# The beginning of the first feed-forward: the input block in two loads, the norm's sums among later products, the third chunk's down slices at its end

## The chip, the cores and the metric

The kernel runs on the 8 cores of one Trainium2 chip, one program on all of them, each with its own part of the sequence. The metric is the device time in microseconds of the slowest core. Engines are called PE (TensorE, matrix products), ACT (ScalarE), DVE (VectorE), POOL (GpSimd) and SP (SyncE, here the queue that issues every load).

## The reference

One layer of an encoder: a half-step feed-forward, attention, and a second half-step feed-forward. The change touches the first feed-forward alone:

```python
def rms_norm(x, g):
    y = xf * lax.rsqrt(jnp.mean(xf * xf, axis=-1, keepdims=True) + RMS_EPS)
    return (y * g.astype(jnp.float32)).astype(x.dtype)

def swiglu(x, w_gate, w_up, w_down):
    return (jax.nn.silu(x @ w_gate) * (x @ w_up)) @ w_down

h = x + 0.5 * rms_norm(swiglu(rms_norm(x, ff1_pre_g), ff1_w_gate, ff1_w_up, ff1_w_down), ff1_post_g)
```

All inputs are fp32, the model width is 1024 and the hidden width 2816.

## The kernel before

Each core holds 1024 columns of x, transposed: 8 row blocks of 128 partitions, in two column tiles of 512. The hidden width is worked off in 22 chunks of 128. To keep fp32 accuracy, every operand is split into a high part (ACT, a rounding copy) and a fine part (DVE, the difference), and each product is three matmuls (`split3`: high x high, high x fine, fine x high; lines L872 to L874).

A chunk's gate and up products are 2 x 2 block products (weights A11, A12 for the gate, A21, A22 for the up part; input blocks B11, B12, B21, B22, the second digit being the column tile). Chunks 0 and 1 do them directly, 96 matmuls each: `chunk_0` and `chunk_1` on PE, with `first_high` and `first_low` for their weights. From chunk 2 (`FIRST`) on, a Strassen-like scheme with sums S1 to S4 of the weights (POOL, `op_add`) and T1 to T4 of the inputs needs 7 products of 12 matmuls. Four of them leave a bank that is copied into `hidden` by ACT (`copy_out`: g0, u1, g1, u0), and S2, S3, S4 write on into a bank only after its copy. `PROGRAM` is PE's order of a chunk: the seven products, and the numbers 0 to 3, which are four slices of the down product (12 matmuls each) of the two chunks before. A down slice needs the hidden parts of these chunks (`hidden_hi` on ACT, `hidden_lo` on DVE), its weights (`down_high`, `down_low`) and a bank that DVE's `add_down` has emptied into y.

The pre-norm is not applied to x but to the products: its squares are summed by ACT (`row_square`, eight of them), DVE spreads them on diagonals (`row_diagonals`), PE sums them with a matrix of ones (`input_sums`, L907 and L909), ACT forms the root (`input_root`) and then loads the table of Silu. Chunk by chunk follow: gate times root (DVE, `first_gate` or `gate_sum`), Silu (ACT, `gate_silu`), times root (POOL, `scale_silu`), times up part (DVE, `first_hide` or `hide`), and the split into `hidden_r`.

Nothing is scheduled at run time: each engine works through a list written out by hand, in order, and semaphores make it wait. `product_done` counts products: 2 and 3 are chunk 0's gate and up half, 4 to 7 are chunk 1's A11, A12, A21, A22. SP's list is in order too: a load whose condition is not met holds all behind it. Order lists by name: `SECOND_ORDER` for chunk 2's weight splits, `FIRST_COPIES` for the copies of chunks 0 and 1, `ADD_ORDER` for POOL's sums.

Before the change PE did chunk 0, the gate half of chunk 1, the norm's sums, the up half of chunk 1, and then chunk 2 by `PROGRAM`: A12, A11, A22, slice 0, S1, S2, slice 1, S4, S3, slices 2 and 3.

Of the kernel before, what the change touches and what calls it, by code (L numbers as in the profile page):

```python
# [42 lines left out]
NB = SLOTS // P  # L43
NT, TT = 2, 512
KC = D_MODEL // P
FF_ITERS = D_FF // P // 2
KH = KC // 2
# [130 lines left out]
OPS = list(PRODUCT)  # L178

PROGRAM = ["A12", "A11", "A22", 0, "S1", "S2", 1, "S4", "S3", 2, 3]  # L180
SECOND_ORDER = ["A11", "S1", "A12", "S2", "S4", "S3", "A22"]
HIGH_ORDER = ["A11", "A12", "A22", "S1", "S2", "S4", "S3"]
LOW_ORDER = ["A11", "A22", "S1", "A12", "S2", "S4", "S3"]
FIRST_COPIES = ["g0", "g1", "u0", "u1"]
# [14 lines left out]
    return FIRST_SPLITS.index((c, op)) + 1  # L199


def product_n(c, op):

    return FIRST_PRODUCTS + len(OPS) * (c - FIRST) + [o for o in PROGRAM if o in OPS].index(op) + 1


def high_n(c, op):
# [14 lines left out]
def copy_n(c, part):  # L222

    return len(COPY_ORDER) * c + (COPY_ORDER if c >= FIRST else FIRST_COPIES).index(part) + 1
# [75 lines left out]
def build_program(nc):  # L300
# [25 lines left out]
    with ctx:  # L326
# [134 lines left out]
        def sem(name):  # L461
            return ctx.enter_context(nc.semaphore(name))
# [9 lines left out]
        setup_v, lam_prod, in_sums, lam_exp, zeroed = (  # L472
            sem(n) for n in ("setup_v", "lam_prod", "in_sums", "lam_exp", "zeroed"))

        ones_ready, diag_ready, x_scaled, t_added, op_hi_x, op_lo_x = (
            sem(n) for n in ("ones_ready", "diag_ready", "x_scaled", "t_added", "op_hi_x", "op_lo_x"))
        a11_in, a21_in, a12_in, a22_in = (sem(n) for n in ("a11_in", "a21_in", "a12_in", "a22_in"))
        wd_in = [sem("wd_in0"), sem("wd_in1")]
        op_added, op_hi_ready, op_ready, wd_hi, wd_ready, product_done, copied, combined = (
# [199 lines left out]
        def _(sp):  # L679
# [57 lines left out]
            def load_x(k):  # L737
                sp.dma_start(x_raw[:, k, :], xT[k, :, :]).then_inc(x_in[k], 16)
# [31 lines left out]
                    sp.dma_start(flat(vadd), past_v[pair + 1, :, :]).then_inc(vadd_in, 16)  # L770

            load_a11(0)
            load_x(0)
            sp.dma_start(gains[:], gains_d).then_inc(gains_in, 16)
            load_a21(0)
            sp.wait_ge(a11_in, 16)
            load_x(1)
# [99 lines left out]
        def _(pe):  # L877
# [33 lines left out]
            def first_slice(c, part, op, row, k):  # L911

                hi_w, lo_w = first_parts(c, op)
                for t in range(NT):
                    if c and (row, k) == (0, 0):
                        pe.wait_ge(copied, copy_n(c - 1, f"{part}{t}"))
                    hi, lo = x_operand(f"B{row + 1}{t + 1}", k)
                    last = split3(pe, ps[:, FIRST_BANK[f"{part}{t}"], :], hi_w[:, k, :], lo_w[:, k, :], hi, lo,
                                  start=(row, k) == (0, 0), stop=(row, k) == (1, KH - 1))
                return last  # L920

            def chunk_0():
                for k in range(KH):
                    pe.wait_ge(op_lo_x, X_SPLIT_N["B12", k])
                    for part, op in (("g", "A11"), ("u", "A21")):
                        if k == 0:
                            pe.wait_ge(op_ready, first_n(0, op))
                        last = first_slice(0, part, op, 0, k)
                last.then_inc(product_done, 1)
                for part, op in (("g", "A12"), ("u", "A22")):  # L930
                    pe.wait_ge(op_ready, first_n(0, op))
                    for k in range(KH):
                        if part == "g":
                            pe.wait_ge(op_lo_x, X_SPLIT_N["B22", k])
                        last = first_slice(0, part, op, 1, k)
                    last.then_inc(product_done, 1)

            def chunk_1():
                for part, ops in (("g", ("A11", "A12")), ("u", ("A21", "A22"))):
                    for row, op in enumerate(ops):  # L940
                        pe.wait_ge(op_ready, first_n(1, op))
                        for k in range(KH):
                            last = first_slice(1, part, op, row, k)
                        last.then_inc(product_done, 1)
                    if part == "g":
                        input_sums()

            def down_slice(c, i):

# [302 lines left out]
            chunk_0()  # L1252
            chunk_1()
            for c in range(FIRST, HIDDEN):
                for item in PROGRAM:
                    if item in OPS:
                        product(c, item)
                    else:
                        down_slice(c, item)
# [100 lines left out]
        def _(act):  # L1360
# [17 lines left out]
            def input_hi(block, j):  # L1378

                hi = x_operand(block, j)[0]  # L1380
                if block[0] == "T":
                    act.wait_ge(t_added, X_ADD_N[block, j])
                    if block != "T1":
                        act.wait_ge(sq_ready, 2 * int(block[1]) - 2)
                    act.activation(hi, x_fp32(block, j), ACT.Copy).then_inc(op_hi_x, 1)
                else:
                    k = x_slice(block, j)
                    act.wait_ge(x_in[k], 16)
                    act.activation(hi, x_fp32(block, j), ACT.Copy, scale=pre_gain(k)).then_inc(op_hi_x, 1)

            def first_high(c, op):
# [29 lines left out]
            def copy_out(c, part):  # L1421

                op = {"g0": "A11", "u1": "S1", "g1": "S2", "u0": "S3"}[part]
                act.wait_ge(product_done, product_n(c, op))
                act.activation(h_part(c, part), ps[:, PRODUCT[op][0], :], ACT.Copy).then_inc(copied, 1)  # L1425

# [61 lines left out]
            def chunk(c):  # L1488
                n = c + 1
                more = n < HIDDEN  # L1490
                if c == 2:
                    down_high(2, 0)
                down_high(c, 1)
                copy_out(c, "g0")
                if more:
# [23 lines left out]
            def first_chunks():  # L1519
# [20 lines left out]
                for n, block in enumerate(("T2", "T3", "T4")):  # L1540
                    row_square(2 * n)
                    row_square(2 * n + 1)
                    if n == 1:
                        for part in FIRST_COPIES[2:]:
                            first_copy(0, part)
                    if n == 2:
                        row_square(6)
                        row_square(7)
                    for j in range(KH):
                        input_hi(block, j)  # L1550
                act.wait_ge(in_sums, 1)
                act.activation(lame[:], bank_pairs[1][:, 0, 0:2], ACT.Exp).then_inc(lam_exp, 1)
                input_root()
                act.preload_act_table_set(SILU)
                act.wait_ge(sq_ready, NB)
                for part in FIRST_COPIES[:2]:
                    first_copy(1, part)
                gate_silu(0, 0)
                gate_silu(0, 1)
                for op in SECOND_ORDER[:4]:  # L1560
                    op_high(2, op)
                gate_silu(1, 0)
                hidden_hi(0, 0)
                gate_silu(1, 1)
                hidden_hi(0, 1)
                op_high(2, "S4")
                op_high(2, "S3")
                for part in FIRST_COPIES[2:]:
                    first_copy(1, part)
                op_high(2, "A22")  # L1570
                for t in range(NT):
                    hidden_hi(1, t)

            act.preload_act_table_set(LN_EXP)
            first_chunks()
            for c in range(FIRST, HIDDEN):
                chunk(c)
            act.preload_act_table_set(LN_EXP)
            for step in ACT_BRIDGE:
# [238 lines left out]
        def _(dve):  # L1818
# [164 lines left out]
            def chunk(c):  # L1983
                n = c + 1
                more = n < HIDDEN
                if c > 2:
                    add_down(c - 1, 3)
                gate_sum(c, 0)
                if more:
                    op_low(n, "A11")  # L1990
                if c == FIRST:
                    down_low(c, 0)
                down_low(c, 1)
                add_down(c, 0)
                if more:
# [18 lines left out]
                    hidden_lo(c, t)  # L2014
                if more:
                    op_low(n, "S3")

            def setup():

# [36 lines left out]
            for j in range(KH):  # L2056
                for block in ("T3", "T2", "T4"):
                    input_add(block, j)
            for block in ("T1", "T2"):
                for j in range(KH):  # L2060
                    input_lo(block, j)
            row_diagonals()
            for block in ("T3", "T4"):
                for j in range(KH):
                    input_lo(block, j)
            first_gate(0, 0)
            first_gate(0, 1)
            for op in SECOND_ORDER[:4]:
                op_low(2, op)
            first_gate(1, 0)  # L2070
            first_hide(0, 0)
            first_gate(1, 1)
            first_hide(0, 1)
            op_low(2, "S4")
            for t in range(NT):
                hidden_lo(0, t)
            op_low(2, "S3")
            op_low(2, "A22")
            for t in range(NT):
                first_hide(1, t)  # L2080
            for t in range(NT):
                hidden_lo(1, t)
            for c in range(FIRST, HIDDEN):
                chunk(c)
                if c == 3:
                    setup()
# [341 lines left out]
        def _(pool):  # L2428
# [26 lines left out]
                pool.tensor_tensor(g, g, rstd[:, tile(t)], ALU.mult).then_inc(scaled_silu, 1)  # L2455

            pool.memset(ones[:], 1.0).then_inc(ones_ready, 1)
            for op in ADD_ORDER[:3]:
                op_add(2, op)
            for t in range(NT):  # L2460
                scale_silu(0, t)
            for t in range(NT):
                scale_silu(1, t)
            op_add(2, "S3")
            for c in range(FIRST, HIDDEN):
                more = c + 1 < HIDDEN
                scale_silu(c, 0)
# [215 lines left out]
```

## Time and profile before

| what | us |
|---|---|
| median of 3 runs | 1174.46 (1173.55 to 1241.8) |
| the profiled execution | 1174.28 |
| span of its slowest core (5) | 1172.5 |
| spans of its other cores | 1166.3 to 1171.9 |
| PE busy | 1122.6 (96% of the span) |
| DVE, ACT, POOL busy | 673.2, 424.5, 260.7 |

The profile is that of core 5. Times in it count from the span's start. A matmul's length in the timeline is that of one alone; back to back they start about every 0.23 us. In the waits, "A <- B: t, n, longest" says that A was idle t us in n places until B ended. The granted clock is 1.00 at 2.4 GHz and 0.50 at 1.2 GHz.

### The profile page before, as it was taken

Reading aid. Unit: us, or ns where it says so; the run is one execution under the profiler, and the core shown is the slowest. Engines: PE = TensorE matmul, PEld = TensorE weight load, DVE = VectorE, ACT = ScalarE, POOL = GpSimd, SP = SyncE. Lnnn points to the kernel's source line nnn. Section 1 sums busy time; section 2 is a strip of 40 time slices with the busy share of each in tenths; the row PEclk is TensorE's granted clock in tenths of the full one; section 3 lists DMA queues with packets and bytes.
Section 4 is the critical chain, followed back from the end, with each engine's and each line's share of the span. In section 5 each row is a group of like instructions: output and inputs, shape, how many; then the busy total and the mean of one; then the engine's idle time right before and its main releaser. Section 6 shows DMA issues by size and latency. Waiting matters only on the chain. (4 is left out here: it accounts for less than half of the span.)

```text
span 1172.5 us, 15625 instructions; the slowest of 8 cores (1166.3 to 1172.5 us)
## 1 busy us (share of the span) xinstructions
PE 1122.6 (96%) x6130; PEld 967.6 (83%) x6130; DVE 673.2 (57%) x1002; ACT 424.5 (36%) x752; POOL 260.7 (22%) x182
## 2 busy tenths in 40 slices
PE   6889999999999999999999999989999999989996
PEld 5668888888888888888888777778999888889996
DVE  6766666666666666666666489666656544331102
ACT  6843333333333333333333255635554422220001
POOL 0132232323222232222322000322332312000001
PEclk9989999999999999999999999989999999899998
DMA  8411221221111211211112351421211211989940
GB/s 256 142 54 54 54 55 54 55 55 54 49 51 54 55 54 54 52 44 57 51 44 52 78 163 51 124 62 43 88 37 47 86 43 32 311 256 320 295 127 19
DMA packets 48393, 106.54 MB, mean 91 GB/s; under 512 B 5696, under 2 KB 18496, under 8 KB 48192
## 3 DMA queue, kind: packets, MB, share of 16 engines
q1 hardware_dynamic: 48320, 105.54, 30.5%
q8 instruction: 49, 0.80, 0.3%
q14 instruction: 24, 0.20, 0.1%
HBM read 103.39 MB, written 2.13 MB: 90 GB/s over the span
## 5 line engine op out<-in xcount | busy, mean ns | idle before, releaser
L872 PE MATMUL ps<-operands_a,op_hi 128*128 128x512 f32 x352 | 137.9, 392 | 11.3 <-DVE b L1861 11.3
L1832 DVE TENSOR_TENSOR op_lo<-op_sum,op_hi 128x512 fp32r<-128x512 f32 x118 | 90.7, 781 | 97.3 <-POOL op_sum L2449 96.1
L874 PE MATMUL ps<-operands_a,op_lo 128*128 128x512 f32 x352 | 137.4, 390 | 0.0
L873 PE MATMUL ps<-operands_a,op_hi 128*128 128x512 f32 x352 | 137.4, 390 | 0.0
L872 PE MATMUL ps<-hidden_r,wdh 128*128 128x512 f32 x320 | 125.6, 392 | 3.2 <-DVE wdl L1867 3.2
L2455 POOL TENSOR_TENSOR hidden<-hidden,rstd 128x512 f32<-128x512 f32 x44 | 68.8, 1565 | 262.4 <-ACT hidden L1470 262.4
L873 PE MATMUL ps<-hidden_r,wdh 128*128 128x512 f32 x320 | 125.4, 392 | 0.0
L874 PE MATMUL ps<-hidden_r,wdl 128*128 128x512 f32 x320 | 125.4, 392 | 0.0
L1979 DVE TENSOR_TENSOR y<-ps,y 128x1024 f32<-128x1024 f32 x72 | 87.7, 1218 | 52.8 <-PE ps L874 52.8
L1425 ACT ACTIVATE hidden<-ps 128x512 f32<-128x512 f32 x80 | 47.9, 598 | 162.1 <-PE ps L874 160.7
L1066 PE MATMUL ps<-x,wh 128*128 128x512 f32 (+1 forms) x320 | 98.5, 381 | 0.2 <-POOL wl L2479 0.2
L872 PE MATMUL ps<-operands_b,op_hi 128*128 128x512 f32 x240 | 93.5, 390 | 2.3 <-DVE op_lo L1832 2.3
L873 PE MATMUL ps<-operands_b,op_hi 128*128 128x512 f32 x240 | 93.4, 389 | 0.0
L874 PE MATMUL ps<-operands_b,op_lo 128*128 128x512 f32 x240 | 93.4, 389 | 0.0
L872 PEld LDWEIGHTS ps<-operands_a,op_hi 128*128 128x128 f32 x352 | 66.5, 189 | 25.1 <-DVE b L1861 11.3
L1224 PE MATMUL ps<-ym,w 128*128 128x132 f32 x704 | 79.9, 276 | 2.4 <-DVE ym L2388 2.3
L1224 PEld LDWEIGHTS ps<-ym,w 128*128 128x128 f32 x704 | 79.4, 190 | 2.8 <-issue 2.5
L1414 ACT ACTIVATE op_hi<-op_sum 128x512 fp32r<-128x512 f32 x118 | 73.7, 625 | 14.3 <-POOL op_sum L2449 7.7
L873 PEld LDWEIGHTS ps<-operands_a,op_hi 128*128 128x128 f32 x352 | 66.5, 189 | 13.8
L874 PEld LDWEIGHTS ps<-operands_a,op_lo 128*128 128x128 f32 x352 | 66.4, 189 | 13.9
L872 PEld LDWEIGHTS ps<-hidden_r,wdh 128*128 128x128 f32 x320 | 60.6, 189 | 16.2 <-issue 3.6
L2479 POOL TENSOR_TENSOR wl<-raw,wh 128x1024 fp32r<-128x1024 f32 x20 | 48.6, 2434 | 111.5 <-ACT wh L1365 111.5
(280 smaller groups left out, 2288.0 us busy)
## 6 DMA issues: line engine op xcount, KB each, us to landing
w<-wg SPq DMA_DIRECT2D x22, 512.0 KB, 8.5
w<-wu SPq DMA_DIRECT2D x22, 512.0 KB, 8.9
w<-wd SPq DMA_DIRECT2D x22, 512.0 KB, 5.9
wd_raw<-wd SPq DMA_DIRECT2D x80, 128.0 KB, 2.3
a_raw<-wg SPq DMA_DIRECT2D x22, 256.0 KB, 4.5
a_raw<-wu SPq DMA_DIRECT2D x22, 256.0 KB, 5.1
op_sum<-wg SPq DMA_DIRECT2D x20, 256.0 KB, 4.2
op_sum<-wu SPq DMA_DIRECT2D x20, 256.0 KB, 2.7
```

What stands on the lines that cost most here:

```text
L872: pe.matmul(out, wa, xa, start=start, stop=False, skip_group_check=True)
L873: pe.matmul(out, wa, xb, start=False, stop=False, skip_group_check=True)
L874: return pe.matmul(out, wb, xa, start=False, stop=stop, skip_group_check=True)
L1066: last = pe.matmul(out, lhsT, rhs, start=(k, n) == todo[0], stop=(k, n) == todo[-1])
L1224: last = pe.matmul(ps[:, gate_bank(c) + j, 0:MQ], w2[:, slot, k, :], ym[:, k, :], start=k == 0, stop=k == KC - 1)
L1414: act.activation(op_hi[:, op_slot(op), :, :], op_fp32(c, op), ACT.Copy).then_inc(op_hi_ready, 1)
L1425: act.activation(h_part(c, part), ps[:, PRODUCT[op][0], :], ACT.Copy).then_inc(copied, 1)
L1832: dve.tensor_tensor(op_lo[:, op_slot(op), :, :], op_fp32(c, op), op_hi[:, op_slot(op), :, :].bitcast(F32), ALU.subtract).then_inc(op_ready, 1)
L1979: dve.tensor_tensor(tiles2(y[:, d, :]), bank, tiles2(y[:, d, :]), ALU.add).then_inc(y_done, 1)
L2455: pool.tensor_tensor(g, g, rstd[:, tile(t)], ALU.mult).then_inc(scaled_silu, 1)
L2479: pool.tensor_tensor(wl[:, slot, :, :], raw[:, slot, :, :], wh[:, slot, :, :].bitcast(F32), ALU.subtract).then_inc(mix_ready, 1)
```

## The change

- SP loads the first row block of x in two halves (column tiles 0 and 1, the second with a semaphore of its own, `x0_second`), behind the gains; A21 of chunk 0 comes after them. PE waits in chunk 0's first row for the fine part of each tile by itself, no longer for the second tile's before both.
- The norm's sums stand on PE between A21 and A22 of chunk 1's up half. On ACT the root and the Silu table come after chunk 1's gate copies and four more weight splits of chunk 2. T4's splits come after the root, the silus and the copies, on ACT and DVE.
- Chunk 2 has an order of its own, `FIRST_PROGRAM`: A11, A12, S1, S2, S4, S3, A22, and then all four down slices. ACT and DVE have a `chunk_first` for it; its down weights are split before it. POOL sums S3 ahead of the silus' scaling. From chunk 3 on all is as before.

The diff, cut where lines only move with their list:

```diff
+FIRST_PROGRAM = ["A11", "A12", "S1", "S2", "S4", "S3", "A22", 0, 1, 2, 3]
-SECOND_ORDER = ["A11", "S1", "A12", "S2", "S4", "S3", "A22"]
+SECOND_ORDER = ["A11", "S1", "S2", "S4", "A12", "S3", "A22"]
...
+def program(c):
+    return PROGRAM if c > FIRST else FIRST_PROGRAM
...
             load_a11(0)
-            load_x(0)
             sp.dma_start(gains[:], gains_d).then_inc(gains_in, 16)
+            sp.dma_start(x_raw[:, 0, tile(0)], xT[0, :, tile(0)]).then_inc(x_in[0], 16)
+            sp.dma_start(x_raw[:, 0, tile(1)], xT[0, :, tile(1)]).then_inc(x0_second, 16)
             load_a21(0)
...
+                    if c == 0 and part == "g" and row == 0:
+                        pe.wait_ge(op_lo_x, X_SPLIT_N[f"B1{t + 1}", k])
...
             def chunk_0():
                 for k in range(KH):
-                    pe.wait_ge(op_lo_x, X_SPLIT_N["B12", k])
...
-                    if part == "g":
-                        input_sums()
+                        if op == "A21":
+                            input_sums()
...
-                for item in PROGRAM:
+                for item in program(c):
...
-                    act.wait_ge(x_in[k], 16)
+                    if (block, j) == ("B12", 0):
+                        act.wait_ge(x0_second, 16)
+                    else:
+                        act.wait_ge(x_in[k], 16)
...
             def copy_out(c, part):
+                if c == FIRST and part == "u1":
+                    act.wait_ge(op_ready, low_n(c, "A22"))
...

-                    if n == 2:
-                        row_square(6)
-                        row_square(7)
-                    for j in range(KH):
-                        input_hi(block, j)
+                    if n < 2:
+                        for j in range(KH):
+                            input_hi(block, j)
+                row_square(6)
+                row_square(7)
+                op_high(2, "A11")
+                act.wait_ge(sq_ready, NB)
+                for part in FIRST_COPIES[:2]:
+                    first_copy(1, part)
+                for op in SECOND_ORDER[1:5]:
+                    op_high(2, op)
                 act.wait_ge(in_sums, 1)
                 act.activation(lame[:], bank_pairs[1][:, 0, 0:2], ACT.Exp).then_inc(lam_exp, 1)
                 input_root()
                 act.preload_act_table_set(SILU)
-                act.wait_ge(sq_ready, NB)
-                for part in FIRST_COPIES[:2]:
-                    first_copy(1, part)
-                gate_silu(0, 0)
-                gate_silu(0, 1)
-                for op in SECOND_ORDER[:4]:
-                    op_high(2, op)
-                gate_silu(1, 0)
-                hidden_hi(0, 0)
-                gate_silu(1, 1)
-                hidden_hi(0, 1)
-                op_high(2, "S4")
-                op_high(2, "S3")
+                for t in range(NT):
+                    gate_silu(0, t)
                 for part in FIRST_COPIES[2:]:
                     first_copy(1, part)
+                op_high(2, "S3")
                 op_high(2, "A22")
                 for t in range(NT):
+                    gate_silu(1, t)
+                for j in range(KH):
+                    input_hi("T4", j)
+                for t in range(NT):
+                    hidden_hi(0, t)
+                for q in range(2):
+                    down_high(2, q)
+                for t in range(NT):
                     hidden_hi(1, t)
+
+            def chunk_first():
+                c, n = FIRST, FIRST + 1
+                copy_out(c, "g0")
+                op_high(n, "A11")
+                op_high(n, "A12")
+                gate_silu(c, 0)
+                for part in ("u1", "g1"):
+                    copy_out(c, part)
+                gate_silu(c, 1)
+                copy_out(c, "u0")
+                for op in ("A22", "S1", "S2", "S4"):
+                    op_high(n, op)
+                for t in range(NT):
+                    hidden_hi(c, t)
+                down_high(n, 0)
+                op_high(n, "S3")
...
+            def chunk_first():
+                c, n = FIRST, FIRST + 1
+                gate_sum(c, 0)
+                op_low(n, "A11")
+                gate_sum(c, 1)
+                up_sums(c)
+                add_down(c, 0)
+                op_low(n, "A22")
+                op_low(n, "S1")
+                add_down(c, 1)
+                op_low(n, "A12")
+                op_low(n, "S2")
+                add_down(c, 2)
+                op_low(n, "S4")
+                for t in range(NT):
+                    hide(c, t)
+                for t in range(NT):
+                    hidden_lo(c, t)
+                down_low(n, 0)
+                op_low(n, "S3")
...
-            for block in ("T1", "T2"):
+            for block in ("T1", "T2", "T3"):
                 for j in range(KH):
                     input_lo(block, j)
             row_diagonals()
-            for block in ("T3", "T4"):
-                for j in range(KH):
-                    input_lo(block, j)
-            first_gate(0, 0)
-            first_gate(0, 1)
-            for op in SECOND_ORDER[:4]:
+            for op in SECOND_ORDER[:5]:
                 op_low(2, op)
-            first_gate(1, 0)
-            first_hide(0, 0)
-            first_gate(1, 1)
-            first_hide(0, 1)
-            op_low(2, "S4")
             for t in range(NT):
-                hidden_lo(0, t)
+                first_gate(0, t)
+            for t in range(NT):
+                first_gate(1, t)
             op_low(2, "S3")
             op_low(2, "A22")
             for t in range(NT):
+                first_hide(0, t)
+            for j in range(KH):
+                input_lo("T4", j)
+            for t in range(NT):
+                hidden_lo(0, t)
+            for t in range(NT):
                 first_hide(1, t)
+            for q in range(2):
+                down_low(2, q)
             for t in range(NT):
                 hidden_lo(1, t)
...
-            for op in ADD_ORDER[:3]:
+            for op in ADD_ORDER:
                 op_add(2, op)
             for t in range(NT):
                 scale_silu(0, t)
             for t in range(NT):
                 scale_silu(1, t)
-            op_add(2, "S3")
```

## Rows read from the trace of the kernel before

**Rows 1.** The page, part 2: busy tenths of PE in 40 equal slices.
```profile
PE   6889999999999999999999999989999999989996
```

**Rows 2.** PE's waits, 0 to 150 us: who waited for whom, total, times, longest.
```profile
PE ps L872 <- DVE b L1861: 11.3, 1, 11.3
PE ps L907 <- DVE rstd L1925: 3.2, 1, 3.2
PE ps L872 <- DVE wdl L1867: 3.2, 1, 3.2
PE ps L872 <- DVE op_lo L1832: 2.3, 1, 2.3
```

**Rows 3.** Windows: length, busy time by engine, granted clock, DMA share, GB/s.
```profile
49.60:53.40 3.80, 3.78 (x7) 1.47 (x7) 3.80 (x7) 0.40 (x1) 0.00 (x0) 0.56 0.00 0
...
72.30:75.30 3.00, 2.96 (x12) 2.17 (x12) 2.48 (x4) 2.38 (x5) 0.00 (x0) 1.00 0.29 96
...
78.50:83.80 5.30, 5.26 (x12) 4.13 (x13) 1.58 (x1) 0.00 (x0) 1.03 (x1) 0.50 0.00 0
```

**Rows 4.** PE's timeline: start, length, line, operation, output from inputs.
```profile
46.02 0.39 PE L874 MATMUL ps<-operands_a,op_lo 128*128 128x512 f32 x1
...
53.39 0.52 PE L872 MATMUL ps<-operands_a,op_hi 128*128 128x512 f32 x1
...
103.06 0.39 PE L872 MATMUL ps<-operands_a,op_hi 128*128 128x512 f32 x1
...
132.97 0.39 PE L872 MATMUL ps<-operands_a,op_hi 128*128 128x512 f32 x1
...
689.06 1.02 PE L1006 MATMUL ps<-sq,ones 128*128 128x512 f32 x2
```

**Rows 5.** The timeline of all engines, the first 11 us.
```profile
2.11 0.43 SPq L699 DMA_DIRECT2D a_raw<-wu  x1
...
8.48 0.63 ACT L1394 ACTIVATE op_hi<-a_raw 128x512 fp32r<-128x512 f32 x1 [3.27 <-DMA a_raw<-wu]
...
9.84 0.75 DVE L1861 SCALAR_TENSOR_TENSOR operands_a<-x_raw,gains_sb,operands_a 128x512 fp32r<-128x512 f32 x1
...
10.51 0.75 DVE L1861 SCALAR_TENSOR_TENSOR b<-x_raw,gains_sb,b 128x512 fp32r<-128x512 f32 x1
```

**Rows 6.** ACT's timeline, 47 to 75 us.
```profile
47.82 2.18 ACT L1385 ACTIVATE operands_b<-sums_b 128x512 fp32r<-128x512 f32 x4
...
55.70 1.28 ACT L1554 ACT_TABLE_LOAD   x1
...
72.92 1.23 ACT L1475 ACTIVATE hidden_r<-hidden 128x512 fp32r<-128x512 f32 x2 [1.44 <-DVE hidden L1940]
74.06 1.13 ACT L1480 ACTIVATE wdh<-wd_raw 128x512 fp32r<-128x512 f32 x2
```

**Rows 7.** DVE's timeline, 47 to 86 us.
```profile
47.95 1.52 DVE L1925 TENSOR_TENSOR rstd<-eye,row_sums 128x1024 f32<-128x1024 f32 x1 [4.38 <-ACT hidden L1371]
...
60.44 1.78 DVE L1832 TENSOR_TENSOR op_lo<-op_sum,op_hi 128x512 fp32r<-128x512 f32 x1
...
65.16 1.77 DVE L1940 TENSOR_TENSOR hidden<-hidden 128x512 f32<-128x512 f32 x1
...
72.21 1.28 DVE L1940 TENSOR_TENSOR hidden<-hidden 128x512 f32<-128x512 f32 x2
...
84.04 1.23 DVE L1981 COPY y<-ps 128x1024 f32<-128x1024 f32 x1 [3.96 <-PE ps L874]
```

**Rows 8.** POOL's timeline: chunk 1's two silus scaled, a weight sum.
```profile
64.77 3.31 POOL L2455 TENSOR_TENSOR hidden<-hidden,rstd 128x512 f32<-128x512 f32 x2 [3.10 <-ACT hidden L1470]
...
87.07 1.29 POOL L2449 TENSOR_TENSOR op_sum<-a_raw,op_sum 128x512 f32<-128x512 f32 x1 [7.54 <-PE ps L874]
```

**Rows 9.** The page, part 6: loads by line, count, size, us to landing.
```profile
op_sum<-wg SPq DMA_DIRECT2D x20, 256.0 KB, 4.2
op_sum<-wu SPq DMA_DIRECT2D x20, 256.0 KB, 2.7
```

More of the change, by code:

```diff
@@ L199, in first_n @@
     return FIRST_SPLITS.index((c, op)) + 1
+def program(c):
+    return PROGRAM if c > FIRST else FIRST_PROGRAM
 def product_n(c, op):
-    return FIRST_PRODUCTS + len(OPS) * (c - FIRST) + [o for o in PROGRAM if o in OPS].index(op) + 1
+    return FIRST_PRODUCTS + len(OPS) * (c - FIRST) + [o for o in program(c) if o in OPS].index(op) + 1
 def high_n(c, op):
@@ L473, in build_program @@
             sem(n) for n in ("setup_v", "lam_prod", "in_sums", "lam_exp", "zeroed"))
-        ones_ready, diag_ready, x_scaled, t_added, op_hi_x, op_lo_x = (
-            sem(n) for n in ("ones_ready", "diag_ready", "x_scaled", "t_added", "op_hi_x", "op_lo_x"))
+        ones_ready, diag_ready, x_scaled, t_added, op_hi_x, op_lo_x, x0_second = (
+            sem(n) for n in ("ones_ready", "diag_ready", "x_scaled", "t_added", "op_hi_x", "op_lo_x", "x0_second"))
         a11_in, a21_in, a12_in, a22_in = (sem(n) for n in ("a11_in", "a21_in", "a12_in", "a22_in"))
@@ L1490, in chunk @@
                 more = n < HIDDEN
-                if c == 2:
-                    down_high(2, 0)
                 down_high(c, 1)
@@ L1554, in first_chunks @@
                 act.preload_act_table_set(SILU)
-                act.wait_ge(sq_ready, NB)
-                for part in FIRST_COPIES[:2]:
-                    first_copy(1, part)
-                gate_silu(0, 0)
-                gate_silu(0, 1)
-                for op in SECOND_ORDER[:4]:
-                    op_high(2, op)
-                gate_silu(1, 0)
-                hidden_hi(0, 0)
-                gate_silu(1, 1)
-                hidden_hi(0, 1)
-                op_high(2, "S4")
-                op_high(2, "S3")
+                for t in range(NT):
+                    gate_silu(0, t)
                 for part in FIRST_COPIES[2:]:
                     first_copy(1, part)
+                op_high(2, "S3")
                 op_high(2, "A22")
                 for t in range(NT):
-                    hidden_hi(1, t)
+                    gate_silu(1, t)
[6 more added lines that the diff above has]
+                for t in range(NT):
+                    hidden_hi(1, t)
+            def chunk_first():
[14 more added lines that the diff above has]
+                op_high(n, "S3")
             act.preload_act_table_set(LN_EXP)
             first_chunks()
-            for c in range(FIRST, HIDDEN):
+            chunk_first()
+            for c in range(FIRST + 1, HIDDEN):
                 chunk(c)
@@ L1985, in chunk @@
                 more = n < HIDDEN
-                if c > 2:
-                    add_down(c - 1, 3)
+                add_down(c - 1, 3)
                 gate_sum(c, 0)
@@ L1990, in chunk @@
                     op_low(n, "A11")
-                if c == FIRST:
-                    down_low(c, 0)
                 down_low(c, 1)
@@ L2079, in _ @@
             for t in range(NT):
+                first_hide(0, t)
[4 more added lines that the diff above has]
+            for t in range(NT):
                 first_hide(1, t)
+            for q in range(2):
+                down_low(2, q)
             for t in range(NT):
                 hidden_lo(1, t)
-            for c in range(FIRST, HIDDEN):
+            chunk_first()
+            for c in range(FIRST + 1, HIDDEN):
                 chunk(c)
```

## The prediction

> **What bounds the kernel now.** I read the page's busy slices first. TensorE (PE) is at 9 tenths or more from the fourth slice to the 26th [rows 1], and the first feed-forward block ends inside these (its square sums run at 689 us, [rows 4]), so there the products alone set the time. Only the first three slices show holes. The table of PE's waits in the first 150 us names all of them [rows 2]: 11.3 us until the first fine part of the input, 3.2 us ahead of the norm's sums (L907), 2.3 us for a fine weight part (op_lo) and 3.2 us for the fine down weights (wdl). Third, windows around these places [rows 3]: the sums ran at a granted clock of 0.56, the first down slice at 0.50, that is 1.2 GHz; the product between the two later waits, behind the wait of 2.3 us, still had 1.00. Last, PE's timeline gives the anchors [rows 4].
>
> The fourth chunk is a clean unit: 7 products and 4 down slices of 12 matmuls, 132 matmuls from 103.06 to 132.97, 0.2266 each. From 53.39 to 103.06 PE issued 48 (up half of chunk 1) and 132 (chunk 2), 40.8 us of work in 49.67 us: **8.9 us lost**. From 46.25 (one step behind the last matmul of the gate half) to 53.39 stand only the sums: 7.1 us. Everything later in this block follows the product count and what comes behind it waits for the block, so a microsecond saved here should be one at the end.
>
> **Part by part.**
>
> *First input block.* PE now waits per half block, so its first matmul needs B11's fine part, done at 9.84 + 0.75 = 10.59, not B12's at 10.51 + 0.75 = 11.26 [rows 5]: 0.7 us. The split of the load does little for this, because ScalarE (ACT) first makes the high part of A21 at 8.48, when that load lands. A21's load is now one place later on SP's queue, and an issue takes 0.43; it may land that much later. Bounds: a gain of 0.8, or a loss of 0.3 if the smaller loads also run worse. I take **0.5**, near the row; PE starts at 10.8.
>
> *Norm's sums.* PE reaches the gate half's end at 45.75, does A21's 24 matmuls (5.4) until 51.2 and then the sums. The diagonal they need is ready at 47.95 + 1.52 = 49.5 [rows 7], and the squares ahead of it hang on loads and splits, not on PE: no wait is left. At full clock a pair of such ones-matmuls is 1.02 busy [rows 4], two pairs 2.0. So 7.1 becomes 2.0: **5.1**. Sums end at 53.2. Root and table load ended 3.6 behind the sums before (55.70 + 1.28 against 53.39) [rows 6]; now 56.8, and two silus (1.1, priced as the pair of down splits) end at 57.9, before the next ACT item is due.
>
> *Products in another order.* A22 of the up half ends at 58.6. Then A11, A12 and S1 come: their high parts are now on ACT ahead of the root, their fine parts on VectorE (DVE) right behind the diagonal, five at 0.64 (half of a pair, 1.28) and 1.1 more for POOL's fourth sum beside them, so done by 54 [rows 7]. The wait of 2.3 (A22 is now last), the wait of 3.2 (down weights are asked for at product 6, about 51, not 59) and the half clock behind it are gone: the **8.9**. Saved in all: 0.5 + 5.1 + 8.9 = 14.5 us.
>
> *What is late next.* S1 ends at 58.6 + 3 x 2.72 = 66.8. S2 writes into A11's bank and waits for the copy g0 of chunk 2. That copy is now the last item of a long ACT list that starts at product 7, at about 58.85: two copies, two weight splits and two silus (1.1 a pair, as the down splits), four T4 splits (2.18), two hidden splits (1.23), two down splits (1.13) [rows 6], 7.8 us, then the two hidden splits of chunk 1, which need DVE. DVE can begin behind ACT's third item, at 60.4, and has 12 operations up to the last product into hidden: S3, A22, two, four T4, two, two. Back to back at 0.6 each that is 7.3, to 67.8. In the same microseconds GpSimd (POOL) scales chunk 1's two silus, 3.3 us [rows 8]. Where POOL scaled silus before, a DVE operation took 1.78 and another 1.77 instead of 0.64 [rows 7]: 1.1 more per POOL operation, 2.2 for two. Bounds: 0, and the 3.3 of both POOL operations. DVE is then done at 70.0, one hidden split (0.6) and the copy (0.6) end at 71.2: **PE waits 4.4 at S2** (2.2 to 5.5).
>
> The Trainium skill (SBUF — State Buffer, section Who interferes with whom) says that a DVE operation with two SBUF inputs and a GpSimd one that reads SBUF exclude each other for a whole instruction. By it both POOL operations would stop DVE for all their 3.3 us, the wait would be 5.5 and the time 1.1 us more than below; the two rows go that way, with two thirds of a POOL operation each.
>
> *The clock.* Both waits of 3.2 us were followed by 1.2 GHz, the one of 2.3 us was not [rows 2, 3]. 4.4 lies with the former, so S2's 12 matmuls should take 5.3 instead of 2.7 us: **2.5** lost. Then S2 ends at 76.5. S4's condition, the copy u1, is queued behind the gate's silu on ACT, which waits for two down splits, two hidden ones and two gate steps on DVE: 70.0 + 6 x 0.6, silu and copy 1.2, about 74.8, so no second wait. If the clock holds, S2 ends at 73.9 and S4 waits 0.9 instead.
>
> *Moved at no cost.* POOL's fourth sum, S3, now stands ahead of the four silu scalings; it runs at product 6, about 51 to 53, and the first silu comes at 57. T4's four splits on ACT and four on DVE move behind the root; only A22 reads T4, last of the seven products, and their time is in the lists above. SP asks for chunk 3's A11 and A21 earlier, because S3 is summed earlier; nothing on SP's queue stands behind them but chunk 3's A12, which product A12 releases early. The new wait of the copy u1 (for A22's fine part, about 62) ends long before the copy's turn.
>
> *Slices at the chunk's end.* Slice 3 needs the second add into y, which on DVE stands behind fine parts of chunk 3's A22 and S1. A22's load is issued when product A22 ends, now last, and lands 2.7 us later [rows 9]; two POOL sums (1.29 each), one fine part (0.64) and the add (1.23) follow [rows 7, 8]: 7.2 us, where PE has three slices, 8.2. Zero is my value, slack 1.0; if the load takes 4.2 as its twin does, 0.5 is lost. Chunk 3 then finds its parts ready, as it did before.
>
> **Sum.** 14.5 - 4.4 - 2.5 = 7.6 us. The profiled execution took 1174.28, 1.8 over its slowest core's span and 0.2 under the median of the runs shown: 1174.3 - 7.6 = **1166.7 us**.
>
> **Rivals.**
> - *The clock holds* behind S2's wait, or the wait is under 3 us. For it: the wait of 2.3. Then 14.5 - 4.4 - 0.9 = 9.2, 1165.1; without POOL's share 14.5 - 2.2 - 0.9 = 11.4, 1162.9. Chance 0.24. Beside it, the Trainium skill (TensorE: Matmul & The Clock Gate, section What's actually happening) has the clock at half by default and released by activity, which the rows of 0.56 and 0.50 bear out; it makes the forecast's case.
> - *The new waits are larger*: POOL's whole 3.3 (1.1 more), the start's loss (0.8 more), slice 3 (0.5): 2.4 over the forecast, 1169.1, or some more. Chance 0.14.
> - *It doesn't do what it says*: the norm's wait only moves, since the copy g0 is queued behind all that hangs on the norm. At a wait of 12 us in S2 all is given back: 1174.3. Against it: 7.8 us on ACT and 7.3 on DVE, whose sum in a row would be needed. Chance 0.04.
> - *Slower than before*: the same 12 DVE operations all run at the pace of 1.77 that one showed beside POOL. That is 12 x 1.13 = 13.6 instead of the 2.2 taken: 11.4 more, 1178.1. It turns the sign where the twelve take 0.63 each beyond the forecast. Against it: POOL has only 3.3 us of work there. Chance 0.03.
>
> **The numbers.** Forecast as above (S2 waits 3 to 5 us, half clock; 1165.2 to 1167.8) 0.55, the rivals 0.24, 0.14, 0.04 and 0.03. The range 1162 to 1169.5 holds the forecast, the held clock and most of the larger waits, a little over 8 in 10. 2% of 1174 is 23.5 us, about what a measurement of this kernel can tell from no change; all losses at the beginning are 14.5, so faster by more is nearly excluded (0.01), and slower by more needs 31 us of waits beyond the forecast (0.01); within 2%: 0.98.
>
> **What the changed profile would show.** First matmul at 10.6 to 11.0; L907 without a wait, clock 1.00, about 2 us for four; no wait on wdl; one wait of 3 to 5 us ahead of S2's first matmul, on ACT's copy into hidden, at about 67, with S2 at a clock near 0.5 behind it; chunk 3's first matmul near 95.5 instead of 103.06. The forecast is wrong if L907 still waits, if S2's wait is under 2 or over 6 us, if slice 3 waits on an add into y, or if chunk 3 starts 8 us earlier and the end does not.

## The result, and the profile after

| kernel | first matmul | chunk 3 starts | from the one to the other | first feed-forward ends | time | ratio to before |
|---|---|---|---|---|---|---|
| before | 10.81 | 101.72 | 90.91 | 687.70 | 1174.4 | |
| changed | 11.43 | 96.66 | 85.23 | 682.64 | 1169.9 | 0.9961 [0.9949, 0.9973] |

The times are medians in us; the four columns before them are means over the eight cores of one profiled execution, read from each core's PE timeline. A ratio sets a kernel beside runs of the kernel before that were taken together with it. Executions in which one die showed a lower granted clock are left out of times and ratios here and below.

So the change gains 4.5 us where 7.6 were forecast, and ends 0.4 us above the range. The sign and the new wait were right. The rows below are of core 5, the core whose rows of before were shown.

PE's waits of the changed kernel, 0 to 150 us:

```profile
PE ps L880 <- DVE operands_a L1895: 11.7, 1, 11.7
PE ps L880 <- issue: 4.3, 1, 4.3
```

Of the four waits of [rows 2] only the first is left, and it has grown from 11.3 to 11.7. One new wait stands in place of the three others. The profile names no releaser for it ("issue"); the lists below do.

Windows of the changed kernel (columns as in [rows 3]): the norm's sums, and S2 behind the new wait:

```profile
52.06:54.18 2.12, 2.12 (x8) 0.87 (x6) 0.83 (x2) 0.00 (x0) 1.71 (x1) 1.00 0.35 106
...
72.40:77.66 5.26, 5.26 (x13) 4.11 (x14) 3.05 (x5) 2.05 (x4) 1.28 (x1) 0.50 0.00 0
```

The sums run at full clock without a wait, in 2.12 us, as forecast (2.0). S2's 12 matmuls run at 1.2 GHz, also as forecast (5.3).

PE's timeline, the anchors that answer to [rows 4]:

```profile
52.06 1.88 PE L915 MATMUL ps<-rstd,ones 128*128 128x512 f32 x4
...
54.18 0.50 PE L880 MATMUL ps<-operands_a,op_hi 128*128 128x512 f32 x1
...
67.72 0.39 PE L882 MATMUL ps<-operands_a,op_lo 128*128 128x512 f32 x1
72.40 0.77 PE L880 MATMUL ps<-operands_b,op_hi 128*128 128x512 f32 x1 [4.29 <-issue]
...
96.89 0.39 PE L880 MATMUL ps<-operands_a,op_hi 128*128 128x512 f32 x1
...
682.86 1.02 PE L1015 MATMUL ps<-sq,ones 128*128 128x512 f32 x2
```

Chunk 3 starts at 96.89 instead of 103.06 and the block ends at 682.86 instead of 689.06. 6.2 us gained at the one place are 6.2 at the other, so a microsecond saved at the beginning does reach the block's end. From S1's end (67.95, one step behind its last matmul) to S2's start are 4.45 us.

The start, from the timeline of all engines, answering to [rows 5]:

```profile
2.58 0.43 SPq L706 DMA_DIRECT2D a_raw<-wu  x1
...
9.43 0.63 ACT L1406 ACTIVATE op_hi<-a_raw 128x512 fp32r<-128x512 f32 x1 [5.23 <-DMA a_raw<-wu]
...
10.79 0.75 DVE L1895 SCALAR_TENSOR_TENSOR operands_a<-x_raw,gains_sb,operands_a 128x512 fp32r<-128x512 f32 x1
11.46 0.75 DVE L1895 SCALAR_TENSOR_TENSOR b<-x_raw,gains_sb,b 128x512 fp32r<-128x512 f32 x1
```

A21's load is issued 0.47 later than before, and its high part, for which ACT waits ahead of all parts of x, comes 0.95 later (9.43 against 8.48).

The lists behind S2's wait, from the timeline of all engines, answering to [rows 6 to 8]:

```profile
59.99 1.09 ACT L1431 ACTIVATE hidden<-ps 128x512 f32<-128x512 f32 x2 [1.06 <-PE ps L882]
...
62.71 3.07 POOL L2508 TENSOR_TENSOR hidden<-hidden,rstd 128x512 f32<-128x512 f32 x2 [1.24 <-ACT hidden L1484]
62.84 3.50 DVE L1974 TENSOR_TENSOR hidden<-hidden 128x512 f32<-128x512 f32 x2
63.05 2.19 ACT L1394 ACTIVATE operands_b<-sums_b 128x512 fp32r<-128x512 f32 x4
...
66.26 2.48 DVE L1893 TENSOR_TENSOR operands_b<-sums_b,operands_b 128x512 fp32r<-128x512 f32 x4
66.91 1.14 ACT L1494 ACTIVATE wdh<-wd_raw 128x512 fp32r<-128x512 f32 x2
...
69.87 1.28 DVE L1974 TENSOR_TENSOR hidden<-hidden 128x512 f32<-128x512 f32 x2
70.58 1.23 ACT L1489 ACTIVATE hidden_r<-hidden 128x512 fp32r<-128x512 f32 x2 [2.54 <-DVE hidden L1974]
71.72 0.58 ACT L1439 ACTIVATE hidden<-ps 128x512 f32<-128x512 f32 x1
...
75.63 1.28 POOL L2508 TENSOR_TENSOR hidden<-hidden,rstd 128x512 f32<-128x512 f32 x1 [9.84 <-ACT hidden L1484]
```

The copy g0 (71.72, into `hidden` from `ps`) is what releases S2 at 72.40. ACT was free from 68.04 to 70.58, but the copy stood behind two hidden splits, and those waited for DVE's second pair of L1974, the products of silu and up part. DVE was late by its first pair, which took 3.50 beside POOL's two scalings; the second pair took 1.28.

### The profile page after: what moved, and what is told of

Read it like the earlier page. It is cut to its first block and busy times, and to the rows that moved or that the text cites. A ratio compares the mean times of both kernels' runs of the same rounds, so it can differ in the third digit from the quotient of the medians.

```text
span 1168.1 us, 15627 instructions; the slowest of 8 cores (1162.2 to 1168.1 us)
## 1 busy us (share of the span) xinstructions
PE 1120.9 (96%) x6130; PEld 967.7 (83%) x6130; DVE 673.2 (58%) x1002; ACT 423.9 (36%) x752; POOL 264.3 (23%) x182
## 5 line engine op out<-in xcount | busy, mean ns | idle before, releaser
L882 PE MATMUL ps<-operands_a,op_lo 128*128 128x512 f32 x352 | 137.4, 390 | 0.0
L882 PE MATMUL ps<-hidden_r,wdl 128*128 128x512 f32 x320 | 124.5, 389 | 0.0
L882 PE MATMUL ps<-operands_b,op_lo 128*128 128x512 f32 x240 | 94.3, 393 | 0.0
L882 PEld LDWEIGHTS ps<-operands_a,op_lo 128*128 128x128 f32 x352 | 66.4, 189 | 13.9
L1075 PE MATMUL ps<-wh,x 128*128 128x256 f32 x384 | 70.2, 283 | 1.0 <-POOL wl L2531 1.0
```

Of the source, the lines that this page charges most:

```text
L882: return pe.matmul(out, wb, xa, start=False, stop=stop, skip_group_check=True)
L1075: last = pe.matmul(out, lhsT, rhs, start=(k, n) == todo[0], stop=(k, n) == todo[-1])
```

## The experiments

Means over the cores as in the table above; e1, e3 and e4 have one time each.

| run | first matmul | chunk 3 starts | from the one to the other | first feed-forward ends | time | ratio to before |
|---|---|---|---|---|---|---|
| e1_whole_load | 10.82 | 95.87 | 85.05 | 681.85 | 1171.0 | |
| e2_copies_early | 11.79 | 89.96 | 78.17 | 675.93 | 1161.6 | 0.9891 [0.9874, 0.9907] |
| e3_short_scaling | 11.30 | 93.31 | 82.01 | 679.28 | 1164.2 | |
| e4_sums_alone | 11.33 | 102.32 | 91.00 | 688.30 | 1176.2 | |
| e5_sums_at_gate_end | 11.30 | 99.60 | 88.31 | 685.57 | 1172.3 | 0.9985 [0.9973, 0.9996] |
| e6_copies_and_b11_first | 7.90 | 87.76 | 79.86 | 673.73 | 1160.5 | 0.9885 [0.9869, 0.9900] |
| e7_copies_whole_load | 10.61 | 88.49 | 77.88 | 674.46 | 1161.4 | 0.9890 [0.9872, 0.9908] |
| e8_whole_load_b11_first | 8.76 | 87.37 | 78.61 | 673.35 | 1160.2 | 0.9882 [0.9866, 0.9897] |

### The copies moved forward on ACT

```diff
                 for j in range(KH):
                     input_hi("T4", j)
+                copy_out(2, "g0")
                 for t in range(NT):
                     hidden_hi(0, t)
                 for q in range(2):
                     down_high(2, q)
+                copy_out(2, "u1")
                 for t in range(NT):
                     hidden_hi(1, t)
...
-                copy_out(c, "g0")
+                copy_out(c, "g1")
                 op_high(n, "A11")
                 op_high(n, "A12")
                 gate_silu(c, 0)
-                for part in ("u1", "g1"):
-                    copy_out(c, part)
```

> The changed kernel with three copies moved forward on ScalarE: g0 right behind T4's splits, u1 ahead of chunk 1's hidden splits, g1 right behind them. Theory (S2 waits only because the copy g0 is queued last, and the half clock comes from that wait): no wait ahead of S2, S2's 12 matmuls in 2.7 us, chunk 3 starts 6.5 to 7 us earlier than with the change (at about 90), time about 1163. Rival (the wait only moves on: S4 waits for u1, or the first down slices for what DVE still has to do): chunk 3 starts less than 3 us earlier, time 1167 or more.

Measured: 1161.6 us, and from the first matmul to chunk 3 7.06 us less than in the changed kernel. The timeline of core 5 has the copy in front of the hidden splits (64.99), and PE goes from S1 to S2 without a wait (S2's first matmul is the one with `operands_b`):

```profile
64.99 0.59 ACT L1439 ACTIVATE hidden<-ps 128x512 f32<-128x512 f32 x1
...
67.59 0.39 PE L882 MATMUL ps<-operands_a,op_lo 128*128 128x512 f32 x1
67.81 0.39 PE L880 MATMUL ps<-operands_b,op_hi 128*128 128x512 f32 x1
...
70.53 0.39 PE L880 MATMUL ps<-operands_a,op_hi 128*128 128x512 f32 x1
...
71.58 0.58 ACT L1439 ACTIVATE hidden<-ps 128x512 f32<-128x512 f32 x1
```

7.06 is the wait (4.45) and the half clock behind it (5.26 - 2.72 = 2.54), which make 6.99. The price that the forecast put on S2, 4.4 and 2.5, is thereby shown whole: the copy needs nothing of DVE, and held S2 only by its place behind splits that hang on DVE. The edit moves u1 and g1 too, and g0 alone was not run. The rows say why u1 had to go along: S4, which needs u1, starts at 70.53, and the first copy behind chunk 1's hidden splits (g1) starts only at 71.58.

### POOL's scaling of chunk 1's silus made short

This kernel scales 8 of each 512 columns of chunk 1's two silus and leaves the rest unscaled.

```diff
                 pool.wait_ge(silu_done, NT * c + t + 1)
+                if c == 1:
+                    g = g[:, 0:8]
+                    pool.tensor_tensor(g, g, rstd[:, 0:8], ALU.mult).then_inc(scaled_silu, 1)
+                    return
```

> The changed kernel, where GpSimd scales only 8 of the 512 columns of each of chunk 1's two silus, so the output of that chunk is not the reference's. Theory (GpSimd's two scalings hold up VectorE's operations beside them, 2.2 us): the pair of VectorE's hidden products that took 3.5 us with the change takes about 1.3, S2's wait falls from 4.45 to about 2.2 us, the clock holds and S2 takes 2.7 us; chunk 3 starts 4 to 4.8 us earlier. Rival (VectorE waits there for something else): the pair stays near 3.5 us and S2's wait at 4.4.

Measured: 1164.2 us, chunk 3 3.2 us nearer to the first matmul. From the timeline of core 5, DVE's first pair of L1974 and S2's first matmul, and then two windows of S2:

```profile
62.70 1.29 DVE L1974 TENSOR_TENSOR hidden<-hidden 128x512 f32<-128x512 f32 x2
...
70.05 0.47 PE L880 MATMUL ps<-operands_b,op_hi 128*128 128x512 f32 x1 [2.09 <-issue]
```

```profile
70.05:71.36 1.31, 1.31 (x5) 1.03 (x6) 1.31 (x3) 0.94 (x2) 0.00 (x0) 0.94 0.00 0
71.36:74.35 2.99, 2.99 (x8) 2.31 (x7) 1.75 (x3) 1.12 (x2) 1.07 (x1) 0.50 0.00 0
```

The pair (products of chunk 0, which need nothing of the two scalings) takes 1.29 instead of 3.50, 2.2 less, and S2's wait is 2.24 instead of 4.45, 2.2 less on every core. So POOL's scaling costs PE 2.2 us here, the value that the forecast took from the rows of 1.78 and 1.77 [rows 7]. The clock did not hold as expected: S2 starts at 0.94 and falls to 0.50 within the product, 4.30 us where 2.72 would do, so 1.0 of the 2.5 comes back and chunk 3 gains less than the 4 to 4.8 expected.

### The norm's sums: moved alone, and moved back

On the kernel before, the sums alone go behind A21 (e4); in the changed kernel, they alone go back to the end of the gate half (e5, the same lines the other way round).

```diff
                         last.then_inc(product_done, 1)
-                    if part == "g":
-                        input_sums()
+                        if op == "A21":
+                            input_sums()
```

> The kernel before with one edit: PE does the norm's sums between A21 and A22 of chunk 1's up half; all else, ScalarE's and VectorE's orders too, as before. By the sum of the prediction (the moved sums alone are worth 5.1 us): chunk 3 starts about 5 us earlier than before. Rival (the old order behind the root gives it back: the fine parts of chunk 2's A12, A11 and A22 come behind the root on ScalarE and VectorE): PE waits about 4 us for A12's fine part and 3 to 4 us for A22's, and chunk 3 starts within 1 us of before (mean 101.7).

Measured: 1176.2 us, chunk 3 as far from the first matmul as before (91.00 against 90.91). PE's waits of core 5 behind the start:

```profile
PE ps L872 <- DVE op_lo L1832: 5.7, 2, 3.7
PE ps L872 <- DVE wdl L1867: 3.2, 1, 3.2
```

The wait of 3.2 ahead of L907 [rows 2] is gone, but the waits for weight parts have grown from 2.3 to 5.7: at chunk 2's first product PE now stands for 3.7, as the rival had it. From the timeline of core 5:

```profile
54.99 1.02 ACT L1463 ACTIVATE rstd<-ps 128x1024 f32<-128x1024 f32 x1
...
60.43 0.63 ACT L1414 ACTIVATE op_hi<-a_raw 128x512 fp32r<-128x512 f32 x1
...
64.25 0.50 PE L872 MATMUL ps<-operands_a,op_hi 128*128 128x512 f32 x1 [3.66 <-DVE op_lo L1832]
```

The sums end at 54.81 in e4 and at 53.39 before, 0.5 of this from a later first matmul, and the weight parts stand behind the root (on ACT the root runs from 54.99 on, the first of these parts at 60.43).

> The changed kernel with one thing undone: the norm's sums stand again at the end of the gate half, the new order of everything else stays. The prediction gave the move 5.1 us, but the same move alone on the kernel before gave nothing at the end, since later waits took it all. Theory 1 (each part is worth what it removes only if nothing later gives it back; here S2's wait hangs on ACT's and DVE's lists, which begin at the root behind the sums): with the sums back, PE waits about 2 to 2.5 us ahead of them for the diagonal, the sums end about 51 instead of 54, so the root and all lists on ACT and DVE come about 3 us earlier, A21's 24 matmuls move behind the sums, and S2's wait shrinks by less than the 2.3 us that the sums' wait costs, or by about as much: chunk 3 starts within 1.5 us of the changed kernel's 96.7 (mean of the cores), the time is 1168.5 to 1171.5 us. Theory 2 (the prediction's terms simply add): S2's wait stays 4.4 and the sums cost 2.3 of wait plus 1 to 2.8 of half clock, chunk 3 starts 3.3 to 5.1 later, 1173 to 1175 us.

Measured: 1172.3 us, chunk 3 2.9 later than in the changed kernel, nearer to theory 2, a little under its numbers, than to theory 1. PE's waits of core 5:

```profile
PE ps L880 <- issue: 4.3, 1, 4.3
PE ps L915 <- DVE rstd L1959: 3.3, 1, 3.3
```

S2's wait is 4.45 again, on all eight cores, though the root is earlier. Its length doesn't depend on the norm: ACT's list starts when PE ends chunk 1's up half (59.99, "<-PE ps L882" above), and S2 comes three products behind that same moment. On core 5 the sums cost 3.47 of wait and 3.55 of their own, 7.0 in all, 4.9 more than the 2.12 in the changed kernel; the forecast had 5.1. The mean over the cores gains only 3.1 between first matmul and chunk 3, since on four cores the wait was under 2.5 us.

So the move is worth 3.1 us with the rest of the change in place, and nothing without it.

### The first block in one load

PE's waits per half are kept; the load alone is undone, in the changed kernel (e1) and with the copies moved forward (e7).

```diff
             load_a11(0)
+            load_x(0)
             sp.dma_start(gains[:], gains_d).then_inc(gains_in, 16)
-            sp.dma_start(x_raw[:, 0, tile(0)], xT[0, :, tile(0)]).then_inc(x_in[0], 16)
-            sp.dma_start(x_raw[:, 0, tile(1)], xT[0, :, tile(1)]).then_inc(x0_second, 16)
             load_a21(0)
...
```

> The changed kernel with the first row block of x loaded whole again, gains and A21 behind it as before; PE still waits per half block. Theory (A21's load comes later because it is issued one place later, behind two smaller loads, and ScalarE stands in front of it): A21's high part starts about 0.9 us earlier than with the change on average over the cores, the first matmul at 10.1 to 10.3 on average (before 10.8, with the change 11.4), chunk 3 about 1.1 us earlier. Rival (the start varies from execution to execution and the loads' order has no part in it): first matmul on average at 11.2 or later.

> The version with the two copies moved forward, and the first input block in one load again, PE's waits per half kept. Theory 1 (the split load puts A21's load one place later and its landing 1 us or more later): A21's high part on ACT starts at a mean of about 8.4 us instead of 9.2 to 9.5 with two loads, the first matmul 2.25 behind it, at 10.6, chunk 3 about 0.7 to 1.1 earlier than with two loads, about 1160.7 us. Theory 2 (what was seen with two loads is scatter between executions): A21's high part at 9 or later, 1161.6 us. The scatter between cores is 1 to 2 us, so the mean of eight cores counts.

A21's high part starts on ACT, mean over the eight cores of one execution, in us (e6 and e8 below put other work ahead of it and are left out):

| one load | two loads |
|---|---|
| before 7.99, e1 8.56, e4 8.50, e7 8.36: mean 8.35 | changed 9.18, e2 9.53, e3 9.04, e5 9.04: mean 9.20 |

No execution with one load is as late as one with two, so the new loads (two halves, the gains ahead of them) cost 0.85 at A21. Single cores scatter more than that (6.51 to 10.85 in e1 alone), which is why e1 shows only 0.6 of it. The waits per half do what they should: the first matmul follows A21's high part by 2.25 us instead of 2.83 in the kernel before. The whole edit of the first block is then a loss of about 0.85 - 0.58 = 0.3 us, not a gain of 0.5. Of the two expectations e7 meets theory 1 in A21 (8.36) and first matmul (10.61), while e1's first matmul, 10.82, lies between its two. In the time the gain isn't seen: e1 is one time above the changed kernel's median, and e7 ends with e2, although its first feed-forward ends 1.5 earlier.

### A21's parts behind the first block's

The cause of the late start is the order on ACT and DVE, A21 ahead of B11. It is turned round on both, with two loads (e6) and with one (e8); both have the copies moved forward.

```diff
                 first_high(0, "A11")
-                first_high(0, "A21")
                 act.wait_ge(gains_in, 16)
                 for j in range(KH):
                     input_hi("B11", j)
                     input_hi("B12", j)
+                    if j == 0:
+                        first_high(0, "A21")
...
```

> The version with the two copies moved forward on ACT (no wait at S2), and in it A21's high and fine part moved behind the first input block's B11 and B12 on ACT and DVE. Theory 1 (the first matmul is late since ACT and DVE make A21's parts, from a load that lands last, ahead of B11's): the first matmul goes from a mean of 11.8 us to 7 to 9.5, and the second half of the first step then waits for A21's fine part, at about 10.5; of the gain, 0.5 to 2 us are left where chunk 3 starts, 1159.5 to 1161 us. Theory 2 (the first input block lands as late as A21, all loads at the start sharing the DMA engines): the first matmul stays over 10.5, and the time within 0.5 of 1161.6.

> Both at once: one load for the first input block and A21's parts behind B11 and B12 on ACT and DVE, with the two copies moved forward. Theory 1: the block lands whole, a little later than a first half would, so the first matmul is at 7.5 to 9.5; A21's parts are ready about 0.8 earlier than with two loads; 1159 to 1160.5 us, the fastest of all or equal to the one with two loads. Theory 2 (all loads share the DMA engines and land together): no difference to the version with one load and the old order, about 1160.7.

Measured: the first matmul at 7.90 and 8.76, the times 1160.5 and 1160.2 us, the two lowest medians of all. The start of e6 and then of e8 on core 5, from the timeline of all engines:

```profile
6.19 0.72 ACT L1401 ACTIVATE operands_a<-x_raw,gains_sb 128x512 fp32r<-128x512 f32 x1 [1.88 <-DMA x_raw<-xT]
...
7.93 0.77 PE L880 MATMUL ps<-operands_a,op_hi 128*128 128x512 f32 x1 [7.93 <-DVE operands_a L1896]
...
8.97 0.72 ACT L1401 ACTIVATE b<-x_raw,gains_sb 128x512 fp32r<-128x512 f32 x1 [2.06 <-DMA x_raw<-xT]
9.70 0.63 ACT L1406 ACTIVATE op_hi<-a_raw 128x512 fp32r<-128x512 f32 x1
```

```profile
5.85 0.72 ACT L1397 ACTIVATE operands_a<-x_raw,gains_sb 128x512 fp32r<-128x512 f32 x1 [1.65 <-DMA gains_sb<-gains]
6.48 0.70 ACT L1397 ACTIVATE b<-x_raw,gains_sb 128x512 fp32r<-128x512 f32 x1
...
7.58 0.76 PE L879 MATMUL ps<-operands_a,op_hi 128*128 128x512 f32 x1 [7.58 <-DVE operands_a L1892]
8.13 0.63 ACT L1402 ACTIVATE op_hi<-a_raw 128x512 fp32r<-128x512 f32 x1 [0.95 <-DMA a_raw<-wu]
```

With one load, both tiles are there for ACT 2.3 us ahead of A21 on this core (5.85 against 8.13); with two, the first is (6.19) and the second comes late (8.97). So x, or its first half, lands ahead of A21, and the order hid it. Of the 3.9 and 1.9 us by which PE starts earlier than in e2 and e7, 2.2 and 1.1 are left at chunk 3. In the time no difference can be told between e2, e6, e7 and e8: the single times of e6 and e8 (1159.5 to 1161.8) overlap those of e2 and e7 (1160.5 to 1162.5).

## Why the prediction went wrong

**What bounds the kernel, and that a saving here reaches the end:** right. Over all kernels the time follows the mean end of the first feed-forward within some 2.5 us (single executions among them): e8 ends it 14.4 us earlier than before and takes 14.2 less.

**First input block:** this is the step that failed. The forecast put a gain of 0.5 on it, "near the row", with a loss of 0.3 as its lower bound. It lost 0.3 by the executions together, 0.4 on core 5 and 0.6 by the mean of the two profiled ones (11.43 against 10.81). The working had seen that A21's load goes one place later, and allowed 0.43 for it; its high part came 0.85 later. Against the sum that is 1.1 us.

**The losses of before:** the second failed step. 14.0 us of the sum (5.1 and 8.9) were read on core 5, the slowest of that execution. From first matmul to chunk 3 core 5 took 91.75, the eight cores 90.91 in the mean, from 87.00 on core 1 to 93.91 on core 3: the norm's wait alone was 2.3 to 5.2 us on the eight. After the change nearly all cores lose the same (84.7 to 86.2), so from first matmul to chunk 3 the mean gains 5.68 and core 5 6.55, 0.9 more.

**Sums, order, clock:** right in kind. On core 5 the sums took 2.12 for 2.0 and S2's wait and its half clock were 4.45 and 5.26 for 4.4 and 5.3. From first matmul to chunk 3 core 5 gained 6.55 where these terms make 14.0 - 6.9 = 7.1. The 0.5 that is missing is small change: some 0.2 in the three sizes, the rest slower first steps behind the sums, behind S2 and in the last slice, each about 0.1, which the sum had left out. With 1.1 and 0.9 that is the 2.5 us by which the mean gain (687.70 - 682.64 = 5.1) falls short of 7.6.

**The rest,** 0.6 us between 5.1 there and 4.5 in the time, is not settled. It is small beside the interval of the ratio, which allows a gain of 3.2 to 6.0 us; 7.6 lies outside. The cores take 480.6 to 484.4 us behind the first feed-forward, and the slowest, core 3, had both a late end of the block (683.70) and a long remainder (484.4). Core 0 has the shortest remainder and waits only 1.3 at a place where the seven others wait 3.2, as all eight did before; that sets core 0 apart and does not explain core 3:

```profile
PE ps L1103 <- DVE spl L2318: 1.3, 1, 1.3
```

**Slices at the chunk's end:** about right. Seven cores show no wait of 0.5 us or more there; core 7 waits 0.6 for the add into y, the half microsecond of the upper bound.

**POOL beside DVE:** the value taken from rows (2.2) was right, and 3.3 was not needed. The Trainium skill (SBUF — State Buffer, Who interferes with whom) has the two engines exclude each other for whole instructions. The trace nearly agrees: DVE's pair and POOL's two ran from 62.71 to 66.34, 3.6 us, where undisturbed ones take 2 x 1.28 on POOL and 1.28 on DVE, 3.8 in a row. By the rule DVE would lose POOL's undisturbed time at most (2.6), not the stretched 3.3 to which the prediction applied it; it lost 2.2.

**Rivals:** "the new waits are larger" came nearest, 1169.1 by its sum; but of its three terms only the start's loss came in the mean (on six of the eight cores, 11.43 against 10.81), and the rest was core 5 standing for all. "The clock holds" didn't come: S2 ran at 0.50 on core 5. In e3, whose wait of 2.24 is under the 3 us that this rival named, S2 lost 1.6 us to the clock all the same. e2 shows what the change gives without S2's two prices: 12.8 us, where the sum had 14.5 before it took them off.

## What to carry to other kernels

When a wait is taken away, look for the next one in the lists of the engines off the path: find the event from which the list runs, add up the list to the item that PE needs, and put that item ahead of all that hangs on another engine. Here a copy of 0.6 us at the wrong place cost 7.1 of the 12.7 us that the changed order can give between the first matmul and chunk 3 (e2 against before), and its wait was the same 4.45 us on every core, in the changed kernel and in e5. Read the losses on all cores before they enter a sum, and try each part both alone and as the only one missing: the sums' move is worth nothing by the one and 3 us by the other.

## What the runs showed of the hardware

**The clock behind short waits.** In e5, PE waits ahead of the sums for a different time on each core, with the same four sums behind. After waits of 1.85, 2.15 and 2.23 us the sums took 2.2 us, after one of 2.43 they took 3.33, and after 2.81 to 4.09 they took 3.55 to 4.19 (not in the order of the waits). Windows of the sums on core 2 (wait 2.15) and on core 6 (wait 4.09), granted clock third from the end:

```profile
48.50:50.70 2.20, 2.18 (x6) 0.96 (x6) 2.20 (x3) 1.84 (x4) 1.01 (x1) 1.00 0.00 0
```

```profile
50.30:54.50 4.20, 4.12 (x6) 1.61 (x6) 4.02 (x5) 1.94 (x4) 1.06 (x1) 0.50 0.00 0
```

A wait of 2.43 had left the clock at 1.00 on core 1 of the kernel before (sums in 2.19), and one of 2.24 was followed by a fall within the product in e3. So on the same wait of 2.43 the price differed by 1.1 us, and a wait alone does not tell it.

**The start of the loads.** With one 512 KB load split into two of 256 KB, and the gains' load moved ahead of them, the next load has the same bytes ahead of it; ACT, which waits for it, started on it 0.85 us later, of which 0.47 is the later issue. What makes the rest was not tried. The trace shows one candidate: SP waits for the first block before it issues the third, and that wait now ends with the first half, so the third block's 512 KB are issued earlier (at 6.01 instead of 6.86, mean of the eight cores in the changed kernel and in the one before), while A21 is still on its way.
